# Filler products at the routing step, and the first projection's order, in a hybrid decoder block

**Profiler page.** The page is one execution under the profiler, slowest core; times in us unless marked ns, Lnnn a source line. Parts: engine busy times, 40 slices in busy tenths (PEclk is TensorE's granted clock), DMA queues, the critical chain, the costliest instruction groups (busy, mean ns, idle before and its releaser), DMA issues.

```text
span 1122.5 us, 13717 instructions
## 1 busy us (share of the span) xinstructions
PE 1098.6 (98%) x5572; PEld 479.9 (43%) x5572; DVE 350.4 (31%) x900; ACT 174.9 (16%) x429; POOL 0.7 (0%) x8
## 2 busy tenths in 40 slices
PE   9999999999999999999999999999999999999996
PEld 7978888633333333333333333333333333333332
DVE  7999973222111111111111111222221111122222
ACT  6311451220100000000000000010000000000002
POOL 0000000000000000000000000000000000000000
PEclk9999999999999999999999999999999999999999
DMA  9554677889999999999999999999999999999995
GB/s 345 188 198 169 259 271 285 349 345 426 428 428 435 434 430 431 431 430 431 433 431 432 434 433 431 431 430 432 432 432 432 433 433 431 431 424 427 429 424 238
DMA packets 26961, 436.84 MB, mean 389 GB/s; under 512 B 3248, under 2 KB 3632, under 8 KB 6192
## 3 DMA queue, kind: packets, MB, share of 16 engines
q1 hardware_dynamic: 26496, 435.59, 92.2%
q10 hardware_dynamic: 432, 0.79, 0.2%
HBM read 434.53 MB, written 1.05 MB: 388 GB/s over the span
## 4 chain that ended last, share of the span: by engine, by line
PE 82%; DMA 12%; DVE 4%; issue 1%; ACT 0%; SPq 0%; DVEq 0%; ACTq 0%
PE ps L1642 35%; PE ps L1684 17%; PE ps L1271 12%; DMA mem<-in_w_moe 12%; PE ps L1592 5%; PE ps L1656 3%; PE ps L1530 2%; PE ps L1664 2%; PE ps L1583 1%; PE ps L1472 1%; DVE late L733 1%; DVE late L1193 1%; DVE late L1190 1%; DVE late L1191 1%; PE ps L1320 1%
## 5 line engine op out<-in xcount | busy, mean ns | idle before, releaser
L1642 PE MATMUL ps<-mem,late 128*64 128x512 f32 x2048 | 459.8, 596 | 6.3 <-DMA mem<-in_w_moe 5.8
L1642 PEld LDWEIGHTS ps<-mem,late 128*64 128x64 f32 x2048 | 141.3, 137 | 291.4 <-issue 283.9
L1684 PE MATMUL ps<-mem,late 128*64 128x512 f32 x1024 | 227.4, 595 | 0.4 <-DMA mem<-in_w_moe 0.4
L1190 DVE TENSOR_SCALAR late<-ps 128x256 f32<-128x256 f32 x64 | 27.2, 425 | 629.8 <-PE ps L1642 629.8
L1271 PE MATMUL ps<-mem 128*128 128x256 f32 (+1 forms) x640 | 136.1, 371 | 0.4 <-DMA mem<-in_w_mix 0.4
L1684 PEld LDWEIGHTS ps<-mem,late 128*64 128x64 f32 x1024 | 70.8, 137 | 133.9 <-issue 133.1
L1271 PEld LDWEIGHTS ps<-mem 128*128 128x128 f32 x640 | 117.1, 190 | 17.5 <-issue 3.9
L1592 PE MATMUL ps<-late 64*128 64x512 f32 x256 | 63.6, 615 | 0.8 <-ACT late L692 0.8
L680 ACT ACTIVATE late<-late 128x256 f32<-128x256 f32 x32 | 13.3, 416 | 319.2 <-DVE late L1190 319.2
L1575 PE MATMUL ps<-xs,late 128*64 128x512 f32 x256 | 61.7, 603 | 0.6 <-DVE late L1138 0.6
L733 DVE TENSOR_TENSOR mem<-mem 128x1024 f32<-128x1024 f32 (+11 forms) x111 | 59.2, 576 | 7.9 <-ACT mem L545 6.3
(11 more groups left out here) (171 smaller groups left out, 526.3 us busy)
## 6 DMA issues: line engine op xcount, KB each, us to landing
mem<-in_w_moe SPq DMA_DIRECT2D x66, 4096.0 KB, 34.2
mem<-in_w_moe SPq DMA_DIRECT2D x48, 2048.0 KB, 14.9
mem<-in_w_mix SPq DMA_DIRECT2D x26, 1024.0 KB, 4.8
mem<-in_w_moe SPq DMA_DIRECT2D x22, 1024.0 KB, 9.6
mem<-in_w_moe SPq DMA_DIRECT2D x4, 512.0 KB, 17.4
out<-xs SPq DMA_DIRECT2D x2, 512.0 KB, 3.4
mem<-in_x_t ACTq DMA_DIRECT2D x3, 256.0 KB, 5.0
mem<-mem SPq DMA_DIRECT2D x12, 64.0 KB, 3.2
```

What stands on the lines that cost most here:

```text
L1190: ve.tensor_scalar(gate_z[:, cols], z[:, 0], LIMIT, None, ALU.min).then_inc(gate_ok, 1)
L1642: i = pe.matmul(ps[64 * n:64 * n + SLOTS, half, :], h_sel[:, k % 4, k // 4, :], w[:, 512 * n:512 * n + 512], start=(k == 0 and half == 0), ...
L1684: i = pe.matmul(ps[64 * q:64 * q + SLOTS, 2, :], act_tile(k), w[:, 512 * q:512 * q + 512], start=(k == 0), stop=(k == KF - 1))
```

**Old kernel.**

| what | before |
| --- | --- |
| time, median of 3 (range) | 1123.2 us (1122.85 to 1124.05) |
| the profiled execution: its own time, its span | 1124.56 us, 1122.5 us |
| TensorE busy over the span | 1098.6 us (98%) |
| VectorE busy, 25 to 140 us | 111.4 of 115 us |
| DMA share and rate, 212 to 218 us, 222 to 226 us | 0.26 at 78 GB/s, 0.74 at 303 GB/s |
| DMA share and rate, 300 to 1100 us | 1.00 at 431 GB/s |
| first refill of expert weights issued at | 227.56 us |

**Task.**

```python
xn = rms_norm(x, norm1_g)                      # x: 256 x 1024, float32
proj = xn @ w_in                               # u is its first 512 columns
u, q, k, v, qi, ki, wi, gs, ga = jnp.split(proj, IN_OFFSETS, axis=-1)
...
logits = (hf @ w_router + b_router)            # hf: rms_norm of the mixed x
vals, idx = lax.top_k(logits, 4)
wts = jax.nn.softmax(vals, axis=-1)
...
for e in range(32):                            # each token uses 4 experts
    z = hf @ w_moe_in[e] + b_moe_in[e]
    zg, zl = min(z[:, ::2], 7), clip(z[:, 1::2], -7, 7)
    act = zg * sigmoid(1.702 * zg) * (zl + 1)
    out = out + gates[:, e:e + 1] * (act @ w_moe_out[e] + b_moe_out[e])
```

**Change tried.** It does four things. `U0`'s weights are laid out by feature half first, and its products take both column tiles of the first four feature tiles before the other four. All four parts of x are issued from ScalarE's queue, where one came from SyncE's. A product of 256 columns, whose result nobody reads, is put ahead of the placement products. The filler before the first gather grows from 192 to 416 columns. Both fillers read `bias_rows` in place of `table`.

```diff
+        x_fill = bias_rows[:, 0:512]
...
             sp.dma_start(wbuf[:, 0, 0:512], io["w_mix"][0, :, 0:512]).then_inc(u0_first[0], 16)
-            sp.dma_start(x1[:, 4:6, :], io["x_t"][:, 4 * T:6 * T].rearrange("p (k t) -> p k t", k=2)).then_inc(
-                x_in[2], 16)
             sp.dma_start(wbuf[:, 0, 512:1024], io["w_mix"][0, :, 512:1024]).then_inc(u0_first[1], 16)
...
-            for n in (0, 1, 3):
+            for n in range(4):
                 ac.dma_start(x1[:, 2 * n:2 * n + 2, :], io["x_t"][:, 2 * n * T:2 * n * T + 2 * T].rearrange(
...
-            def mean_between(step):
-                if step == 0:
-                    pe.wait_ge(u0_first[1], 16)
-                if step == 1:
-                    chunk_arrived(pe, "U0")
-                if step == 2:
-                    pe.wait_ge(ones_ok, 1)
-                    pe.wait_ge(sq_sum, 1)
-                    pe.matmul(ps[:, 2, 0:T], ones, squares[:, 0, :], start=True, stop=True).then_inc(mean_done, 1)
-
-            pe.wait_ge(u0_first[0], 16)
-            feature_job("U0", x_g, KD, 0, wide("U0"), ready=lambda k: pe.wait_ge(x_g_ok, k + 1), between=mean_between)
+            def first_job():
+
+                b = job("U0")
+                slot = wbuf[:, CHUNK["U0"] % NBUF, :].rearrange("p (h m k n) -> p h m k n", h=2, m=2, k=4)
+                for h in range(2):
+                    for m in range(2):
+                        if h == 0:
+                            pe.wait_ge(u0_first[m], 16)
+                        elif m == 0:
+                            chunk_arrived(pe, "U0")
+                        for k in range(4):
+                            if m == 0:
+                                pe.wait_ge(x_g_ok, 4 * h + k + 1)
+                            i = pe.matmul(b[:, m * T:m * T + T], slot[:, h, m, k, :], x_g[:, 4 * h + k, :],
+                                          start=((h, m, k) == (0, 0, 0)), stop=(h == 1 and k == 3), skip_group_check=True)
+                            if (h, m, k) == (1, 1, 1):
+                                pe.wait_ge(ones_ok, 1)
+                                pe.wait_ge(sq_sum, 1)
+                                pe.matmul(ps[:, 2, 0:T], ones, squares[:, 0, :], start=True, stop=True).then_inc(
+                                    mean_done, 1)
+                i.then_inc(rot_done, 1)
+
+            first_job()
...
+            def keep_clock(n):
+
+                pe.matmul(ps[:, 1, 0:n], ident, x_fill[:, 0:n], start=True, stop=True)
+
+            pe.wait_ge(bias_in, 16)
+            keep_clock(256)
             pe.wait_ge(tok_ok, KD)
             pe.wait_ge(picked_ok, 1)
...
-            def keep_clock():
-
-                pe.matmul(ps[:, 1, 0:TB_TRI], ident, table[:, 0:TB_TRI], start=True, stop=True)
...
-                    keep_clock()
+                    keep_clock(416)
...
+    chunks["U0"] = w[:, c_u:c_u + 256].reshape(2, 4, P, 2, P).transpose(2, 0, 3, 1, 4).reshape(P, SW)
```

More of the change, by code:

```diff
@@ L1855, in mix_weights @@
         chunks[f"W{n}"] = wide_rows(a["w_out"].reshape(D, D)[:, 256 * n:256 * n + 256])
+    chunks["U0"] = w[:, c_u:c_u + 256].reshape(2, 4, P, 2, P).transpose(2, 0, 3, 1, 4).reshape(P, SW)
+    chunks["U1"] = wide_rows(w[:, c_u + 256:c_u + 512])
     for n in range(2):
-        chunks[f"U{n}"] = wide_rows(w[:, c_u + 256 * n:c_u + 256 * n + 256])
         chunks[f"Q{n}"] = wide_rows(halves(w[:, c_q + 256 * n:c_q + 256 * n + 256], 4).reshape(D, 256))
```

**Forecast.** The prediction took TensorE, hardly pausing before the expert stage, to be on the path in both places. Gather 1.6, transposes 0.2 and first job 0.4 made 2.2 us off 1123.2, so 1121.0 us, range 1119.8 to 1123.2.

**Outcome.** Change in run time: +0.13%.

The changed kernel takes 1124.99 us (median of 20 runs, 1123.5 to 1126.44) where the kernel before takes 1123.18 us (20 runs beside it): ratio 1.0013, 95% interval 1.0007 to 1.0019. It is slower by 0.13%, or 1.8 us. The profiled execution took 1125.62 us, its span 1123.5 us.

What follows compares the result with a forecast made beforehand.

Steps and rivals of the forecast that it cites:

- TensorE is on the path at the front: Before the expert stage: TensorE hardly pauses, its first expert product releases the first weight refill, so time won reaches the end.
- The first job, with both column tiles taken on the first half of the features, wins 0.6 us: TensorE's first job: eight products run in place of four and end near 10.0 us, 0.6 us won.
- A later x costs 0.2 of the 0.6 us won: First job: the last part of x, fourth in one queue, delays VectorE, so 0.4 us of 0.6 is kept.
- My way to the other side: Routing and first job: clock falls anyway, x lands 0.7 us later, VectorE delays TensorE; 1123.9 us, slower given 0.07.
- Filler products hold TensorE's clock at the routing step: Routing: fillers in TensorE's waits keep 2.4 GHz; gather gives back 1.6 us, transposes about 0.2; chance 0.6.
- The term of the sum for a median run: Routing's share of the forecast sum: 1.6 us at the gather plus 0.2 us at the transposes behind it.

**Why it came out slower: the last part of x came later, and the routing gain was one execution's.**

**The main cause is the move of x to one queue.** With x alone moved to ScalarE's queue, and nothing else of the change, the kernel took 1124.82 us, ratio 1.0017 (1.0007 to 1.0027) to the kernel before; the whole change measured 1.0013 (1.0007 to 1.0019). The whole change with x put back took 1122.87 us, 0.9997 (0.9988 to 1.0006). The path is the mean of squares of x, which TensorE needs as one product in its first job: the last part of x landed at 12.4 us in the changed kernel's profile, ScalarE's squares of it started at 12.44 instead of about 8.3, VectorE took up the sums at 13.60 instead of 9.39, the product that totals them started at 16.15 instead of 12.46, and TensorE started the third job on its list 2.9 us late (25.60 against 22.69) and reached the routing step behind the mixer, where the tokens are placed with their experts, 3.3 us late. The profiled executions line up by this one time:

| kernel | squares of the last part of x start | third job starts | that execution's own time |
| --- | --- | --- | --- |
| fillers alone | 8.49 | 22.74 | 1123.35 us |
| all but x | 8.57 | 22.89 | 1123.77 us |
| all, later weights held back | 9.50 | 22.66 | 1123.37 us |
| all, second job's weights in 2 KB rows | 9.60 | 22.76 | 1123.50 us |
| x alone | 10.00 | 24.03 | 1124.65 us |
| all (the changed kernel) | 12.44 | 25.60 | 1125.62 us |

With squares that start by 9.6 us the third job starts at 22.66 to 22.89; in the two executions with later squares the job and the end are later too. The order of the first job isn't the same in all rows: with the fillers alone and with x alone it is the old one. (The kernel before isn't in this table: its profiled execution, 1124.56 us, lost its time at the gather.) The changed kernel's profiled delay is larger than its median loss of 1.8 us. Part of it is lost on the way: against the execution with the fillers alone, whose gather ran at the same clock, the first refill came 3.3 us later (229.58 against 226.32), but the execution took only 2.3 us longer (1125.62 against 1123.35). And one profile for each kernel doesn't show how the landing of x spreads.

**What holds x up is the loads beside it.** With the second job's weights, and the loads behind them in SyncE's queue, held until x had landed, and x still all in ScalarE's queue, the kernel took 1123.19 us, 0.9998 (0.9989 to 1.0007), and the squares started at 9.50. In the changed kernel's profile SyncE's queue and ScalarE's moved 137 and 132 packets between 7 and 9 us, but 0.58 and 0.24 MB; after that ScalarE's last 19 packets took 3.4 us beside 248 of SyncE's. The Trainium skill, on the page "DMA: Bandwidth & Descriptors", section "Queues, rings and completion order", says that each DMA engine takes turns between its queues a packet at a time. The near equal counts between 7 and 9 us would fit that, if the profile's packets are those of the page, which no run here shows. Between 10 and 12 us ScalarE's queue moved one packet in each half microsecond beside 24 to 50 of SyncE's (half-microsecond windows of the same trace). From 10 to 11 us SyncE's queue moved 0.40 MB, which over 16 engines is, by an estimate, one and a half packets of 8 KB for each engine in a half microsecond; one late engine that alternates between the queues would look like this. The views don't tell the engines apart, so why so few packets took so long stays open. Bringing the second job's weights in rows of 2 KB gave 1123.87 us, 1.0008 (0.9999 to 1.0017), which doesn't settle whether the rows' size matters.

**The prediction, step by step.**

- *TensorE is on the path at the front, and time won or lost there reaches the end.* Held in direction, not in full: against the profile of before the first refill of expert weights moved by 2.0 us, the final store by 1.6 and the span by 1.0.
- *The first job, with both column tiles taken on the first half of the features, wins 0.6 us.* This didn't come. With the later weights held back the job ran 28 records (14 products) without a pause, but the third job started at 22.66 against 22.69 before: the product with ones waited 0.57 us for the sums of squares, which VectorE took up at 10.66 (9.39 before). I had priced the job by its weights; the sums, which hang on the last part of x, come next. With x in its old place the sums weren't late for TensorE, but the second piece of weights came at 9.09 us (8.90 before), and the ninth record needs that piece in either order. So the win hung on taking x out of the way of that piece, which is the edit that costs.
- *A later x costs 0.2 of the 0.6 us won.* This step failed: the wait was named, but far too small. My way to the other side put x 0.7 us late; its squares started 4.1 us late in the profile, and the edit that moves it costs 1.7 us by itself (1124.82 less 1123.16).
- *Filler products hold TensorE's clock at the routing step, which gives back 1.6 us at the gather (the product that picks the first expert's tokens) and 0.2 behind it, at a chance of 0.6.* The mechanism was seen in profiles, and the fillers delayed nothing (with them alone the placement products started at 219.77 against 219.71, and the products ahead of the first filler were as much later, 216.99 against 216.93). The price was too high even there: the gather went from 3.24 to 1.94 us, so 1.3, as a part of it had still run at the full clock (the granted clock was 1.00 until 221.5 us and 0.83 from there to 222.0), and the transposes behind it took 0.66 us in both. The step that failed is the price for a median run, which I took from one execution. Of 48 runs of the kernel before, 39 had a mean granted clock of 0.998 or more; the profiled one had 0.997. With the fillers alone the median was 1123.35 us against 1123.16, ratio 0.9999 (0.9990 to 1.0008). The term of the sum for a median run was about 0, not 1.8. Whether the clock fell at this very place in the 9 others isn't shown: they have no trace.

Put together: 0 at routing, 0 for the new order and 1.7 us lost on x give about 1124.8 us; 1125.0 was measured. The forecast of 1121.0 was off by 4.0: about 1.8 from the clock, 0.6 from the first job and 1.5 from x.

**What to carry to other kernels.**

Before a load is moved to another queue, look at what streams beside it at the time and who needs its last byte: two queues share the same DMA engines (72.1% and 32.5% of their time between 7 and 9 us here), and a small load at the tail of one can be kept waiting by the loads in the other (12.4 us to land, 9.4 with those held back), so hold back what isn't needed yet. A gap closed on one engine is worth only the distance to the next thing that engine waits for; follow each input of the next product to its own arrival. A drop of the granted clock in one profile is one execution's: compare the mean clock and the times of all runs before a price is put on it.

**What the runs showed of the hardware that was not expected.**

- The same program had TensorE's clock nearly full in most executions and lower in others: 39 of 48 runs of the kernel before had a mean clock of 0.998 or 0.999, 9 had 0.995 to 0.997. With x alone moved, which puts the routing step 1.3 us later, the profiled gather ran at 2.4 GHz (1.94 us) with the old short filler. The Trainium skill's page "TensorE: Matmul & The Clock Gate", section "Part 1: The HAM clock gate (the "warmup" mystery)", says that the chip's watch over activity isn't tied to the kernel's start; such differences between runs of one program agree with it.
- A transfer of 256 KB that was issued before 2.6 us landed only at 12.4 us. In the last 3.4 us its queue moved 0.02 MB, while the 16 DMA engines moved 1.39 MB for the other queue.
